# First iteration of a normed product with k outermost over all four weight pieces

## The chip, the cores and the metric

The kernel runs on one NeuronCore of a Trainium2 chip. Its engines are TensorE (PE: matmuls, with PEld for the loads of their stationary operand), VectorE (DVE), ScalarE (ACT), GpSimd (POOL) and SyncE (SP, which issues DMAs here). The metric is the time of one execution on the device in microseconds (us), the median of several runs.

## The reference

The reference runs two blocks of two layers each over 256 tokens of width 1024; the first block also carries 256 context tokens, so its moving operand has 512 columns until the context is no longer needed. Each layer is a half-weighted SwiGLU feed-forward, a mixer and a second feed-forward, all behind an RMS norm. In the first block scale, shift and gate of each norm come from a product of the conditioning vector with a weight called ada.

```
h = _rmsnorm_2(x, ffn_pre_norm[l])
x = x + 0.5 * _swiglu_2(h, ffn_pre_w_gate[l], ffn_pre_w_up[l], ffn_pre_w_down[l])
h = _rmsnorm_2(x, mix_norm[l])
x = x + _retention_dilated_mixer(h, ab_w_in[l // 2], ab_w_out[l // 2])   # or _gla_mixer
h = _rmsnorm_2(x, ffn_post_norm[l])
x = x + 0.5 * _swiglu_2(h, ffn_post_w_gate[l], ffn_post_w_up[l], ffn_post_w_down[l])
# _swiglu_2: (silu(h @ wg) * (h @ wu)) @ wd, hidden width 2816
```

The mixers are windowed attention and differential attention in the first block, retention with dilated attention and gated linear attention in the second.

## The kernel before

Everything is held transposed: the model width lies on the partitions in 8 tiles (index k), the tokens are the columns. A weight piece is a block of 1024 x 128 of a weight matrix, 512 KB in float32, which is loaded into one of four buffers `raw`. To keep float32 accuracy the weight is split into a high part WH (ScalarE, line 1054, rounded to a shorter format) and the rest WL (VectorE, line 1324). The input is split in the same way into XH and XL. For each k, a piece takes three matmuls: WH with XH (line 671), WH with XL (672), WL with XH (673). One piece is 8 x 3 = 24 matmuls.

A product is a `Gemm`. The kinds that the change touches are "up" (gate and up weights of a feed-forward, pieces in the order gate, up, gate, up) and "proj" (the input projection of a mixer). One iteration of such a product works on four pieces, j = b = 0 to 3, into four PSUM banks. ScalarE reads banks 0 and 2 (SiLU for "up", line 1070; a copy for "proj", line 1073), VectorE reads banks 1 and 3 (the product with the SiLU, line 1399, or a copy, line 1402).

The order of work is written out by hand, engine by engine, and held together by semaphores. The ones that matter here: `piece_done` counts pieces that TensorE has finished, `split_done` counts WL written, `act_bank` and `dve_bank` count banks that were read, `n_low` counts k tiles of the normed input that are ready. WH of the next use of buffer j waits for `piece_done` of the piece that lies in it (line 1053); WL waits for WH; the next piece waits for WL (line 676 and what follows). In the order of ScalarE and VectorE, the refill of buffer j comes after the evacuation of bank j in the same iteration. SyncE's load of `raw` waits for the split that frees `raw`, so it runs a round ahead.

There are fifteen such products, and in each the first iteration is written apart (`fresh_pieces`); the rest is a hardware loop in which `piece` runs one piece after the other. Twelve have a norm right ahead of them, whose k tiles arrive one by one. Three take an input that an earlier product has used already: those that begin in the trace at 800.08, 1332.33 and 1541.53 us. The moving operand has 512 columns in seven products (beginning at 78.53, 459.18, 754.00, 800.08, 1134.78, 1332.33 and 1541.53 us) and 256 in eight (1514.71, 1769.89, 1982.30, 2182.96, 2395.51, 2596.09, 2795.52 and 3005.29 us). In the products of the first feed-forwards, VectorE also computes dot products of the rows of ada (line 1342) between its other work.

Of the kernel before, what the change touches and what calls it, by code (L numbers as in the profile page):

```python
# [148 lines left out]
def build(nc, A):  # L149
    ctx = ExitStack()  # L150
    with ctx:
# [489 lines left out]
        def _(pe):  # L641
# [5 lines left out]
            def ada_piece(g, i, j, b):  # L647


                pe.wait_ge(split_done, i * g.n + (g.p0 + j + 1))  # L650
                if b == 0 and (g.a0 > 0 or not isinstance(i, int)):
                    pe.wait_ge(ada_rows, i + g.a0)
                for k in range(2):
                    c = c4[:, 2 * b + k, :]
                    nc.tensor.matmul(bank[7][0:4, :], c, wide(WH, j % 4)[:, k, :], start=(b == 0 and k == 0), stop=False)
                    last = nc.tensor.matmul(bank[7][0:4, :], c, wide(WL, j % 4)[:, k, :], start=False, stop=(b == 3 and k == 1))
                last.then_inc(piece_done, 1)

            def ada_turn(g, i):

                pe.wait_ge(ada_rows, i + (g.a0 + 1))
                if g.a0 > 0 or not isinstance(i, int):
                    pe.wait_ge(ada_out, i + g.a0)
                for c in range(4):
                    last = nc.tensor.matmul(bank[6][:, 2 * c:2 * c + 2], sums[:, c * P:(c + 1) * P], fold[:, :], start=True, stop=True)
                last.then_inc(ada_turned, 1)

            def three(g, j, b, k, start, stop):
                high, low = g.rhs(k + (DT * (b % 3) if g.down else 0), g.t)
                o = (bank[4 + (b // 3 if g.down else b) % 2] if g.kind == "res" else bank[b])[:, 0:g.t]  # L670
                nc.tensor.matmul(o, WH[:, j % 4, k, :], high, start=start, stop=False)  # L671
                nc.tensor.matmul(o, WH[:, j % 4, k, :], low, start=False, stop=False)  # L672
                return nc.tensor.matmul(o, WL[:, j % 4, k, :], high, start=False, stop=stop)  # L673

            def piece(g, i, j, b, first):
                a = b % 2
                pe.wait_ge(split_done, i * g.n + (g.p0 + j + 1))
                d, part = (b // 3, b % 3) if g.down else (b, 0)
                final = part == 2 or not g.down
                if g.kind == "res":  # L680
                    if part == 0:
                        pe.wait_ge(res_done, 4 * i + (g.r0 + d + 1))
                else:
                    pe.wait_ge(dve_bank if a else act_bank, 2 * (g.e0 + i) + (1 + b // 2))
                for k in range(g.depth(j)):
                    if first and g.kind == "res" and d == 0:
                        pe.wait_ge(*g.ready(k + DT * part))
                    last = three(g, j, b, k, k == 0 and part == 0, k == g.depth(j) - 1 and final)
                last.then_inc(piece_done, 1)

            def fresh_pieces(g, group):

                for k in range(DT):
                    for n, (j, b) in enumerate(group):
                        if k == 0:
                            pe.wait_ge(split_done, g.p0 + j + 1)
                            pe.wait_ge(dve_bank if b % 2 else act_bank, 2 * g.e0 + (1 + b // 2))
                        if n == 0:
                            pe.wait_ge(*g.ready(k))
                        last = three(g, j, b, k, k == 0, k == DT - 1)  # L700
                        if k == DT - 1:
                            last.then_inc(piece_done, 1)

            def square_sum(n, at, slot=None):

                pe.wait_ge(sq_ready, at + (DT * n["i"] + 1))
                nc.tensor.matmul(bank[6][:, 0:n["t"]], ones_d[:, :], sq[:, at % 2 if slot is None else slot, 0:n["t"]],  # L707
                                 start=slot is None and at == 0, stop=slot is None and at == DT - 1).then_inc(sq_sum, 1)

            def gemm(g):  # L710
                def turn(i, first):
                    tile = 0
                    for j, (kind, b) in enumerate(g.order):
                        if kind == "w":
                            piece(g, i, j, b, first)
                            if g.norm and (b % 3 == 2 or not g.down):
                                if tile or not first:
                                    square_sum(g.norm, g.tiles * i + tile - 1, None if first else (tile - 1) % 2)
                                tile += 1
                        else:  # L720
                            ada_piece(g, i, j, b)
                    if g.kind == "ada":
                        ada_turn(g, i)
                if g.kind in ("up", "proj"):
                    fresh_pieces(g, [(j, b) for j, (_, b) in enumerate(g.order)][:3])
                    piece(g, 0, 3, 3, True)
                else:
                    turn(0, True)
                with pe.Fori(1, g.iters) as i:
                    turn(i, False)  # L730
                if g.norm:
                    square_sum(g.norm, DT - 1)
# [290 lines left out]
            for kind, what in steps:  # L1023
                if kind == "gemm":
                    gemm(what)
                elif kind == "norm":
                    norm_sums(what)
                elif kind == "mix":
                    mixes[what]()
# [756 lines left out]
```

## Time and profile before

| | us |
|---|---|
| median of 3 runs (3205.24 to 3214.29) | 3205.74 |
| the profiled execution | 3212.98 |
| its span | 3211.1 |
| TensorE matmuls busy | 2961.3 (92%) |
| TensorE weight loads busy | 2582.4 (80%) |
| VectorE busy | 1749.3 (54%) |
| ScalarE busy | 1236.8 (39%) |

A profile's times count from the start of the span. Weight loads overlap matmuls. The matmuls are pipelined: one of 256 columns is shown as 0.28 us long, but the next starts earlier, so the rate is read from the starts. The granted clock is a share of TensorE's full 2.4 GHz; it has two levels, 1.00 and 0.50.

### The profile page before, as it was taken

The numbers are of one execution on the slowest core, as the hardware profiler recorded it, in microseconds if no ns is written. First come the engines' busy times: TensorE is split into PE (matmuls) and PEld (weight loads), VectorE is DVE, ScalarE is ACT, GpSimd is POOL, SyncE is SP. The second block draws the span as 40 slices with busy tenths as digits, with TensorE's granted clock in tenths as the row PEclk, the third lists the DMA queues.
The fourth block names the chain that finished last, engine by engine and source line by source line (L and its number), as shares of the span: only waits on it lengthen the run. The fifth ranks groups of instructions, "written<-read, shape, count | busy, mean of one in ns | idle before, by whom it ended". The sixth has DMA issues, their size and how long they took to land.

```text
span 3211.1 us, 46476 instructions
## 1 busy us (share of the span) xinstructions
PE 2961.3 (92%) x17472; PEld 2582.4 (80%) x17472; DVE 1749.3 (54%) x2676; ACT 1236.8 (39%) x1794; POOL 88.4 (3%) x160
## 2 busy tenths in 40 slices
PE   5999999999999999998977998999699999986998
PEld 2888776777888778877856998999479999985898
DVE  5877344336775287624355655555545555543554
ACT  4332223333222243322234554544335455433453
POOL 0000001000000000000000000000000000000000
PEclk8999999789999999999998998999779999995999
DMA  6565222003664256432311554555116555540454
GB/s 238 169 193 191 91 76 87 1 21 113 202 194 142 89 152 195 151 94 80 119 39 47 164 179 130 184 177 191 52 53 191 178 168 179 153 157 0 138 181 127
DMA packets 119314, 424.12 MB, mean 132 GB/s; under 512 B 13408, under 2 KB 14448, under 8 KB 119072
## 3 DMA queue, kind: packets, MB, share of 16 engines
q1 hardware_dynamic: 98496, 350.27, 34.7%
q0 software_dynamic: 19664, 71.23, 7.1%
q8 instruction: 78, 1.28, 0.2%
q10 hardware_dynamic: 1040, 1.05, 0.1%
q14 instruction: 36, 0.29, 0.0%
HBM read 421.45 MB, written 1.05 MB: 132 GB/s over the span
## 4 chain that ended last, share of the span: by engine, by line
PE 88%; DVE 6%; ACT 3%; issue 2%; DMA 1%; POOL 0%; DVEq 0%; ACTq 0%; POOLq 0%
PE bank L671 26%; PE bank L672 26%; PE bank L673 26%; PE bank L707 2%; PE bank L868 2%; PE bank L854 1%; DVE rstd L1447 1%; ACT d_s L1154 1%; DVE d_s L1526 1%; PE bank L769 1%; PE bank L833 1%; PE bank L836 0%; PE bank L788 0%; DVE tn L1555 0%; DVE tn L1455 0%
## 5 line engine op out<-in xcount | busy, mean ns | idle before, releaser
L671 PE MATMUL bank<-XH,WH 128*128 128x256 f32 (+1 forms) x3776 | 1234.6, 327 | 72.4 <-DVE XL L1464 40.0
L1324 DVE TENSOR_TENSOR WL<-raw,WH 128x1024 fp32r<-128x1024 f32 (+1 forms) x684 | 820.2, 1201 | 830.7 <-ACT WH L1054 827.4
L672 PE MATMUL bank<-XL,WH 128*128 128x256 f32 (+1 forms) x3776 | 1224.9, 324 | 0.0
L673 PE MATMUL bank<-XH,WL 128*128 128x256 f32 (+1 forms) x3776 | 1223.8, 324 | 0.0
L1054 ACT ACTIVATE WH<-raw 128x1024 fp32r<-128x1024 f32 (+1 forms) x684 | 706.0, 1037 | 1003.6 <-PE bank L673 976.2
L671 PEld LDWEIGHTS bank<-XH,WH 128*128 128x128 f32 x3776 | 732.3, 194 | 136.0 <-issue 70.6
L672 PEld LDWEIGHTS bank<-XL,WH 128*128 128x128 f32 x3776 | 732.5, 194 | 54.3 <-issue 1.4
L673 PEld LDWEIGHTS bank<-XH,WL 128*128 128x128 f32 x3776 | 731.6, 194 | 53.8
L671 PE MATMUL bank<-HH,WH 128*128 128x256 f32 (+1 forms) x1408 | 469.0, 333 | 0.0
L673 PE MATMUL bank<-HH,WL 128*128 128x256 f32 (+1 forms) x1408 | 456.4, 324 | 0.0
L672 PE MATMUL bank<-HL,WH 128*128 128x256 f32 (+1 forms) x1408 | 456.2, 324 | 0.0
L1342 DVE CUSTOM_DVE_ANT_0 a_prod<-a_rows,c_all 128x1024 bf16<-128x1024 f32 x248 | 302.9, 1221 | 4.3
L672 PEld LDWEIGHTS bank<-HL,WH 128*128 128x128 f32 x1408 | 265.5, 189 | 28.6 <-issue 4.3
L671 PEld LDWEIGHTS bank<-HH,WH 128*128 128x128 f32 x1408 | 265.5, 189 | 28.4 <-issue 4.3
L673 PEld LDWEIGHTS bank<-HH,WL 128*128 128x128 f32 x1408 | 265.2, 188 | 24.2
L1070 ACT ACTIVATE sg<-bank 128x256 f32<-128x256 f32 (+1 forms) x176 | 81.4, 463 | 366.1 <-PE bank L673 366.0
L1431 DVE TENSOR_TENSOR HL<-tn,HH 128x256 f32 (+3 forms) x176 | 91.8, 522 | 117.3 <-ACT HH L1095 117.3
L1399 DVE TENSOR_TENSOR tn<-sg,bank 128x256 f32<-128x256 f32 (+1 forms) x176 | 91.4, 519 | 47.0 <-PE bank L673 47.0
L707 PE MATMUL bank<-sq,ones_d 128*128 128x256 f32 (+1 forms) x224 | 87.9, 487 | 18.7 <-ACT sq L1090 11.6
L1095 ACT ACTIVATE HH<-tn 128x256 f32 (+3 forms) x176 | 86.2, 490 | 47.3 <-DVE tn L1399 47.3
L628 POOL DMA_DIRECT2D a_rows<-in_ada_t x124 | 65.7, 530 | 1035.3 <-DVE a_acc L1342 1035.3
L1411 DVE SCALAR_TENSOR_TENSOR xT<-bank,gates,xT 128x256 f32<-128x256 f32 x80 | 35.8, 480 | 99.3 <-PE bank L673 99.3
(297 smaller groups left out, 1720.8 us busy)
## 6 DMA issues: line engine op xcount, KB each, us to landing
a_rows<-in_ada_t POOLq DMA_DIRECT2D x124, 512.0 KB, 3.8
raw<-in_ffn_w_gate SPq DMA_DIRECT2D x88, 512.0 KB, 3.5
raw<-in_ffn_w_up SPq DMA_DIRECT2D x88, 512.0 KB, 4.2
raw<-in_ffn_w_down SPq DMA_DIRECT2D x64, 512.0 KB, 3.5
raw<-in_ffn_pre_w_gate SPq DMA_DIRECT2D x44, 512.0 KB, 3.5
raw<-in_ffn_pre_w_up SPq DMA_DIRECT2D x44, 512.0 KB, 3.8
raw<-in_ffn_post_w_gate SPq DMA_DIRECT2D x44, 512.0 KB, 3.5
raw<-in_ffn_post_w_up SPq DMA_DIRECT2D x44, 512.0 KB, 3.6
```

The source lines that it names most:

```text
L628: pool.dma_start(a_rows[:, t % 2, :].rearrange("p (k n) -> p k n", k=DT), at("ada_t", t)).then_inc(ada_in[t % 2], 16)
L671: nc.tensor.matmul(o, WH[:, j % 4, k, :], high, start=start, stop=False)
L672: nc.tensor.matmul(o, WH[:, j % 4, k, :], low, start=False, stop=False)
L673: return nc.tensor.matmul(o, WL[:, j % 4, k, :], high, start=False, stop=stop)
L707: nc.tensor.matmul(bank[6][:, 0:n["t"]], ones_d[:, :], sq[:, at % 2 if slot is None else slot, 0:n["t"]], start=slot is None and at == 0, ...
L1054: nc.scalar.activation(WH[:, b, 0:g.depth(j), :], raw[:, b, 0:g.depth(j), :], ACTF.Copy).then_inc(h_done, 1)
L1070: nc.scalar.activation(sg[:, b // 2, 0:t], bank[b][:, 0:t], ACTF.Silu).then_inc(act_bank, 1)
L1095: nc.scalar.activation(HH[:, bass.ds(f, 1), 0:g.t], hf[:, half:half + 1, 0:g.t], ACTF.Copy).then_inc(hid_high, 1)
L1324: nc.vector.tensor_tensor(WL[:, b, 0:d, :], raw[:, b, 0:d, :], WH[:, b, 0:d, :].bitcast(F32), ALU.subtract).then_inc(split_done, 1)
L1342: nc.vector.tensor_tensor_reduce(out=a_prod[:, :], in0=a_rows[:, b % 2, :], in1=c_all[:, half, :], scale=1.0, scalar=0.0, op0=ALU.mult, op ...
L1399: nc.vector.tensor_tensor(hf[:, half, 0:t], sg[:, half, 0:t], bank[b][:, 0:t], ALU.mult).then_inc(dve_bank, 1)
L1431: nc.vector.tensor_tensor(HL[:, bass.ds(f, 1), 0:g.t], hf[:, half:half + 1, 0:g.t], HH[:, bass.ds(f, 1), 0:g.t].bitcast(F32), ALU.subtract ...
```

## The change

In the first iteration of an "up" or "proj" product the kernel before hands three of the four pieces to `fresh_pieces`, which goes through the k tiles and, for each of them, through the pieces; the fourth piece then runs alone through its eight k tiles. The changed kernel hands over all four.

```
                 if g.kind in ("up", "proj"):
-                    fresh_pieces(g, [(j, b) for j, (_, b) in enumerate(g.order)][:3])
-                    piece(g, 0, 3, 3, True)
+                    fresh_pieces(g, [(j, b) for j, (_, b) in enumerate(g.order)])
                 else:
                     turn(0, True)
```

The function that takes them is unchanged:

```
def fresh_pieces(g, group):
    for k in range(DT):
        for n, (j, b) in enumerate(group):
            if k == 0:
                pe.wait_ge(split_done, g.p0 + j + 1)
                pe.wait_ge(dve_bank if b % 2 else act_bank, 2 * g.e0 + (1 + b // 2))
            if n == 0:
                pe.wait_ge(*g.ready(k))
            last = three(g, j, b, k, k == 0, k == DT - 1)
            if k == DT - 1:
                last.then_inc(piece_done, 1)
```

The order of the other engines is the same. On TensorE, the start of the first feed-forward's product, from the third piece's first matmul on, stood like this before (WH, WL: weight parts; XH, XL: input parts; the names in brackets are the semaphores waited for):

```order
L671 MATMUL bank<-XH,WH 128x512 [waits act_bank,split_done]
L672 MATMUL bank<-XL,WH 128x512
L673 MATMUL bank<-XH,WL 128x512
L671 MATMUL bank<-XH,WH 128x512 [waits n_low]
L672 MATMUL bank<-XL,WH 128x512
```

Now it reads:

```order
L671 MATMUL bank<-XH,WH 128x512 [waits act_bank,split_done]
L672 MATMUL bank<-XL,WH 128x512
L673 MATMUL bank<-XH,WL 128x512
L671 MATMUL bank<-XH,WH 128x512 [waits dve_bank,split_done]
L672 MATMUL bank<-XL,WH 128x512
L673 MATMUL bank<-XH,WL 128x512
L671 MATMUL bank<-XH,WH 128x512 [waits n_low]
```

The fourth piece's first three matmuls, with their waits for a bank and for WL, have moved from behind the three pieces' 72 matmuls to a place behind nine.

At the end of the same iteration, from the third piece's last three matmuls on, the order before was this; the fourth piece begins with its waits and goes on for 24 matmuls, of which three are shown:

```order
L671 MATMUL bank<-XH,WH 128x512
L672 MATMUL bank<-XL,WH 128x512
L673 MATMUL bank<-XH,WL 128x512
L671 MATMUL bank<-XH,WH 128x512 [waits dve_bank,split_done]
L672 MATMUL bank<-XL,WH 128x512
L673 MATMUL bank<-XH,WL 128x512
```

Now, from the same place on, the fourth piece has three matmuls left, and the loop over the other iterations follows (L684 is the wait for the weights of its first piece):

```order
L671 MATMUL bank<-XH,WH 128x512
L672 MATMUL bank<-XL,WH 128x512
L673 MATMUL bank<-XH,WL 128x512
L671 MATMUL bank<-XH,WH 128x512
L672 MATMUL bank<-XL,WH 128x512
L673 MATMUL bank<-XH,WL 128x512
L728 UNCONDITIONAL_BRANCH
L728 ISA
L684 ISA [waits split_done]
L671 MATMUL bank<-XH,WH 128x512 [waits act_bank]
```

Between the first piece's last matmul and the wait for the next weights of its buffer, there stood 6 + 24 matmuls; now there stand 9.

## Rows read from the trace of the kernel before

**Rows 1.** The page: busy time and share by engine; chain that ended last.
```profile
PE 2961.3 (92%) x17472; PEld 2582.4 (80%) x17472; DVE 1749.3 (54%) x2676; ACT 1236.8 (39%) x1794; POOL 88.4 (3%) x160
...
PE 88%; DVE 6%; ACT 3%; issue 2%; DMA 1%; POOL 0%; DVEq 0%; ACTq 0%; POOLq 0%
```

**Rows 2.** List of waits of TensorE: total us, times, longest us.
```profile
PE bank L671 <- DVE XL L1464: 40.0, 8, 7.2
...
PE bank L671 <- DVE XL L1468: 23.2, 6, 3.9
```

**Rows 3.** Timeline, TensorE, product at 1769.89: start, us, engine, line, [idle before].
```profile
1769.89 0.55 PE L671 MATMUL bank<-XH,WH 128*128 128x256 f32 x1 [4.03 <-DVE XL L1464]
...
1779.14 0.28 PE L673 MATMUL bank<-XH,WL 128*128 128x256 f32 x1
...
1782.86 0.28 PE L671 MATMUL bank<-XH,WH 128*128 128x256 f32 x1
```

**Rows 4.** Timeline, VectorE, the same product.
```profile
1769.25 0.48 DVE L1464 SCALAR_TENSOR_TENSOR XL<-tn,mods,XH 128x256 fp32r<-128x256 f32 x1 [0.18 <-ACT XH L1133]
...
1770.18 0.48 DVE L1464 SCALAR_TENSOR_TENSOR XL<-tn,mods,XH 128x256 fp32r<-128x256 f32 x1
...
1780.83 1.23 DVE L1324 TENSOR_TENSOR WL<-raw,WH 128x1024 fp32r<-128x1024 f32 x1 [4.92 <-ACT WH L1054]
...
1782.30 1.22 DVE L1324 TENSOR_TENSOR WL<-raw,WH 128x1024 fp32r<-128x1024 f32 x1
...
1783.92 1.23 DVE L1324 TENSOR_TENSOR WL<-raw,WH 128x1024 fp32r<-128x1024 f32 x1
```

**Rows 5.** Timeline, ScalarE, the same product.
```profile
1779.46 0.38 ACT L1070 ACTIVATE sg<-bank 128x256 f32<-128x256 f32 x1 [2.78 <-PE bank L673]
1779.74 2.00 ACT L1054 ACTIVATE WH<-raw 128x1024 fp32r<-128x1024 f32 x2
```

**Rows 6.** Timeline, TensorE, products at 754.00 and 800.08.
```profile
771.29 0.39 PE L673 MATMUL bank<-XH,WL 128*128 128x512 f32 x1
...
778.32 0.39 PE L671 MATMUL bank<-XH,WH 128*128 128x512 f32 x1
...
800.08 0.39 PE L671 MATMUL bank<-XH,WH 128*128 128x512 f32 x1
```

**Rows 7.** Timeline, VectorE, the same two products.
```profile
773.30 1.23 DVE L1324 TENSOR_TENSOR WL<-raw,WH 128x1024 fp32r<-128x1024 f32 x1 [8.13 <-ACT WH L1054]
...
777.45 1.22 DVE L1324 TENSOR_TENSOR WL<-raw,WH 128x1024 fp32r<-128x1024 f32 x1
...
798.28 1.22 DVE L1324 TENSOR_TENSOR WL<-raw,WH 128x1024 fp32r<-128x1024 f32 x1
...
802.42 1.22 DVE L1324 TENSOR_TENSOR WL<-raw,WH 128x1024 fp32r<-128x1024 f32 x1
```

**Rows 8.** Timeline, all engines, start of the product at 1332.33.
```profile
1332.33 0.39 PE L671 MATMUL bank<-XH,WH 128*128 128x512 f32 x1
...
1333.68 1.22 DVE L1324 TENSOR_TENSOR WL<-raw,WH 128x1024 fp32r<-128x1024 f32 x1 [0.26 <-ACT WH L1054]
```

**Rows 9.** Timeline, TensorE, product at 1514.71.
```profile
1523.16 0.39 PE L671 MATMUL bank<-XH,WH 128*128 128x256 f32 x1 [0.29 <-DVE XL L1464]
...
1524.87 0.39 PE L671 MATMUL bank<-XH,WH 128*128 128x256 f32 x1 [0.37 <-DVE XL L1464]
```

**Rows 10.** Stretches: from:to, length, busy by engine (count), granted clock, DMA share.
```profile
771.00:800.00 29.00, 29.00 (x130) 24.02 (x129) 26.49 (x39) 10.71 (x14) 3.17 (x6) 1.00 0.64 204
...
1769.70:1773.00 3.30, 3.11 (x14) 3.14 (x15) 3.16 (x9) 1.52 (x3) 0.00 (x0) 0.50 0.00 0
1670.00:1684.00 14.00, 8.04 (x48) 4.98 (x48) 8.85 (x30) 6.32 (x19) 0.00 (x0) 1.00 0.00 1
600.00:609.00 9.00, 7.06 (x51) 5.24 (x50) 4.96 (x14) 3.29 (x7) 0.00 (x0) 1.00 0.00 0
609.20:615.80 6.60, 6.60 (x31) 5.66 (x31) 1.45 (x3) 2.16 (x4) 0.00 (x0) 0.50 0.00 0
```

## The prediction

> **What bounds the kernel now.** I read the page's shares and its chain of waits first: TensorE's matmuls are busy 92% of the span and hold 88% of the chain [rows 1]. Every product of the block is a run of matmuls on that chain, so a microsecond in which TensorE waits inside a product is a microsecond of the whole. Second, the list of waits, for what the fifteen first iterations wait for. Matmuls of line 671 wait for the normed input (XL) 8 + 6 = 14 times [rows 2]. Twelve products stand right behind a norm, and each waits once, for its first k tile; the other two waits are in one product, at 1514.71 us. So in eleven of the twelve TensorE, once started, never waits for a k tile with three pieces under way. Third, the timeline of one such product (moving width 256): in the fence of VectorE, XL of one k tile comes 0.93 us after the one before (1769.25, 1770.18) [rows 4], while nine matmuls at 0.120 us need 1.08 us (spacing: 1779.14 to 1782.86 is 31 matmuls) [rows 3]. The input comes faster than even three pieces use it; a fourth has no waiting time to fill.
>
> **The change part by part.** Matmuls, weight loads and their number stay. A first iteration was 72 matmuls k outermost and then 24 of the fourth piece; now it is 96 k outermost. The cost of those 96 is the same 96 spacings.
>
> *The gain.* Only the product at 1514.71 us has waits between k tiles: 0.29 and 0.37 us idle [rows 9], each with the 0.28 - 0.12 = 0.16 us in which the last matmul before it still drains [rows 3]: 0.98 us. With twelve matmuls per k tile it should go: **-1.0 us**.
>
> *The new wait behind the first iteration.* The four weight buffers come free piece by piece, and refilling one is a chain: evacuate or SiLU on ScalarE, WH on ScalarE, WL on VectorE, then the first matmul. Before, pieces 0 to 2 ended together, and the fourth piece's 24 matmuls covered the chain. Now all four end together and the cover is gone. The old trace shows the same chain after the three pieces, so I take its length from there.
> At width 256, product at 1769.89 us: the last matmul of piece 0 starts 1779.14 and ends 1779.42 [rows 3]. SiLU starts 1779.46, WH 1779.74 (two in 2.00 us) [rows 5], WL 1780.83 and ends 1782.06 [rows 4], 2.64 us after piece 0. From the end of a VectorE write to the matmul that waits for it the norm shows 1769.73 to 1769.89, 0.16 us [rows 3, 4]. So the second iteration can start at +2.80. Without a wait it would start ten spacings after the start of piece 0's last matmul (three matmuls each for pieces 1 to 3 stand between), at 1.20 - 0.28 = +0.92. The wait is 1.88 us. Is piece 1 late after it? Its WL ends 1783.52, +4.10, and it is wanted at 2.80 + 24 x 0.120 = +5.68; piece 2 is ready at +5.73 (1785.15), wanted at +8.56. One wait, then none. Eight products have this width: 8 x 1.88 = **15.0 us**.
> At width 512, product at 754.00 us: the spacing is (778.32 - 771.29) / 31 = 0.227 us and piece 0 ends 771.29 + 0.39 = 771.68 [rows 6]. WL ends 774.53 [rows 7], +2.85, so the start is at +3.01 instead of 2.27 - 0.39 = +1.88: 1.13 us. Piece 1 is ready at 778.67, +6.99, wanted at 3.01 + 5.45 = +8.46. Seven products: 7 x 1.13 = **7.9 us**. Bounds: the chain can't be shorter than its two engine steps, 1.0 + 1.23 us, which leaves 1.3 and 0.35 us (13 in all); were TensorE's start after a loop branch slower by as much again as the 0.16 us seen, 2 us more.
>
> *The new wait at the start of a product with no norm ahead.* There are three (800.08, 1332.33, 1541.53 us). Piece 3's weights are now wanted after nine matmuls, instead of after 72. At 1332.33 that is 1334.37; WL is written from 1333.68 for 1.22 us [rows 8], so the matmul starts 1335.06: 0.7 us. I take the same for 1541.53 (an estimate): together **1.4 us**.
> At 800.08 VectorE is behind: from the first WL at 773.30 on it works without a break, also on the dot products of the ada rows (26.49 of 29 us busy, the first 2.3 us idle) [rows 7, 10]. Its order of work does not depend on TensorE here, so I keep its times relative to the end of piece 0 (771.68): piece 2 of the product ready at 799.50, +27.82, piece 3 at 803.64, +31.96. Before, the product began at 800.08, +28.40 [rows 6], and wanted piece 3 late. Now it would begin at 3.01 + 96 x 0.227 = +24.80, want piece 2 at +26.16 and wait until 27.98 (1.82 us), then piece 3 at +28.66 and wait until 32.12 (3.46 us): **5.3 us**. What is queued behind that wait is all of TensorE; ScalarE and VectorE only get ahead. If VectorE's dots were moved earlier by idle time I don't see, this term falls to 0.7.
>
> *The clock.* After the long idle before a norm, matmuls run at the lower of the two levels for a while: from 1769.70 to 1773.00 us the granted clock is 0.50 (1.2 GHz) [rows 10], and the 65 matmuls from 1769.89 to 1779.14 take 9.25 us where 65 x 0.120 = 7.8, so 1.45 us are lost. The double wait at 800.08 is of that size, so I add **1.5 us** there. For waits of 1.9 us between dense matmuls the trace has no row; the nearest are mixers. In the differential attention, TensorE is busy 8.04 of 14.00 us and the clock stays 1.00; in the windowed attention it is busy 7.06 of 9.00 us at 1.00, and then 6.6 us run at 0.50 [rows 10]. I take the first, because a product's matmuls fill the array with 256 to 512 columns like the scores there, and keep the second as a rival.
> The Trainium skill (TensorE: Matmul & The Clock Gate, "A second HAM failure mode: psum-queue depth-cycling") says that a matmul loop that pauses often for short times between its groups swings between the levels. By that rule most of the fifteen waits would cost 1.45 us more. The rows bear it out once and contradict it once.
>
> *Sum.* -1.0 + 15.0 + 7.9 + 1.4 + 5.3 + 1.5 = +30.1 us. The profiled execution took 3212.98 us (span 3211.1 and 1.9 around it), 0.2% over the median of 3205.74; it would become 3243, and the median **3236 us**. Nothing takes it back later: after each product TensorE is again what the chain runs through. ScalarE, VectorE and SP keep their order, and SP's weight loads for the second iteration wait for splits that were made long before.
>
> **The rivals.**
> *Each wait pulls the clock down.* For it: the windowed attention row. Against: the differential attention row, and the waits are 1.1 us in seven places. If it happens in all of the eight narrow products and half of the wide ones, 12 x 1.45 = 17 us come on top: 3253; with longer spells at the lower level up to 3260.
> *The norm, not TensorE, sets the pace of the first iterations (other side).* Then the fourth piece fills waits: at most 21 matmuls per product move in front of the last k tile, 21 x 0.120 = 2.5 us in eight and 21 x 0.227 = 4.8 us in the four wide ones behind a norm, 39 us gained against the 31 us of new costs: 3198, not slower. It decides from a k tile that comes later than the nine matmuls of the one before, 1.08 us at width 256. For it: the two waits of rows 9. Against: rows 2 and the 0.93 us step.
> *The waits are absorbed.* If the second iterations or the down products waited for something else anyway (weights, hidden parts), a later start would be free: 3206. Against: no row of line 671 waiting for WL is in the list of waits of rows 2, and the matmuls run from 1779.14 to 1782.86 without a gap.
> *The change doesn't act.* In TensorE's order the fourth piece's first matmul does stand behind the third's, with its two waits, so I give this nothing.
>
> **How the numbers follow.** Forecast as summed: 0.79, its own range 3220 (the lower bounds of the chains, and the 800.08 term at 0.7) to 3245 (all of it plus a few clock spells). Clock rival: 0.14. Waits absorbed: 0.05. Norm-bound: 0.02. What a measurement here can tell from no change is about 0.3%, 9.6 us. The forecast and the clock rival are slower by more than that, except some 0.02 of the forecast's low tail; absorbed is within; norm-bound is split between within and faster. Slower 0.91, same 0.08, faster 0.01. The range 3220 to 3256 leaves out the absorbed and norm-bound cases and the top of the clock rival.
>
> **What would show it.** In the new profile each of the fifteen products should show a wait of line 671 for WL (line 1323 then) at its second iteration, near 1.9 us at width 256 and 1.1 us at 512, and three products a wait for WL at their start, the one in the second half of the ada part above 3 us. The waits for XL should fall from 14 to 12. I am wrong if the waits for WL are few or short; if the granted clock falls behind each of them; or if the spacing of matmuls across four pieces is not the 0.120 and 0.227 us of three.

## The result, and the profile after

The changed kernel takes 3243.79 us in the median of 7 runs (3226.98 to 3247.44), the kernel before 3205.74 us in the median of 7 runs on the same chips (3198.62 to 3218.92). The ratio is 1.0091, with a 95% interval of 1.0064 to 1.0119: 29 us slower, between 21 and 38. The two medians alone lie 38 us apart, because the runs of each kernel fall into two groups some 15 us apart, and the median stands in the upper group after the change and in the lower one before. The profiled executions differ by 32.0 us in span, 3211.1 to 3243.1.

TensorE does the same work: 2962.7 us busy in place of 2961.3 [rows 1]. What is new is in the list of waits of TensorE after the change (columns as in [rows 2]; the lines have moved up by one behind line 722):

```profile
PE bank L671 <- DVE XL L1463: 39.4, 6, 7.2
PE bank L671 <- DVE WL L1323: 26.1, 19, 3.2
...
PE bank L671 <- DVE XL L1467: 23.2, 6, 3.9
```

The waits for the normed input have gone from 14 to 12, one for each norm. Line 671 now waits 19 times for WL, where it never did: once in each of the fifteen products at the second iteration, and four times at the starts of the three products with no norm ahead (two of them in one product).

The product that began at 1769.89 us begins at 1790.83 now. Its timeline on TensorE, which answers to [rows 3], from the last matmul of piece 0 to the last of piece 3 and the first of the second iteration:

```profile
1803.80 0.28 PE L673 MATMUL bank<-XH,WL 128*128 128x256 f32 x1
...
1804.88 0.28 PE L673 MATMUL bank<-XH,WL 128*128 128x256 f32 x1
...
1806.85 0.38 PE L671 MATMUL bank<-XH,WH 128*128 128x256 f32 x1 [1.69 <-DVE WL L1323]
```

ScalarE and then VectorE in the same place (to [rows 4, 5]):

```profile
1796.34 1.28 ACT L1069 ACT_TABLE_LOAD   x1
1804.12 0.38 ACT L1069 ACTIVATE sg<-bank 128x256 f32<-128x256 f32 x1 [6.49 <-PE bank L673]
1804.40 1.99 ACT L1053 ACTIVATE WH<-raw 128x1024 fp32r<-128x1024 f32 x2
```

```profile
1805.48 1.22 DVE L1323 TENSOR_TENSOR WL<-raw,WH 128x1024 fp32r<-128x1024 f32 x1 [8.64 <-ACT WH L1053]
```

The reader sees the chain of the old trace again, step by step: piece 0 ends at 1804.08, SiLU, WH, WL until 1806.70, the matmul 0.15 us later, 2.77 us after piece 0. Only the cover is missing: piece 3's last matmul starts 1.08 us after piece 0's, and then TensorE has nothing. From start to start the gap is 1806.85 - 1804.88 = 1.97 us, 0.12 of it the usual spacing, so the wait costs 1.85 us. The next matmul starts 0.22 us later (1807.07), not 0.12: starting again costs another 0.1 us. (ScalarE's table load, the first of its rows, is long over here; it matters in one of the experiments.)

The product that began at 800.08 begins at 804.70. Its two waits at the start, on TensorE (to [rows 6]):

```profile
807.76 0.50 PE L671 MATMUL bank<-XH,WH 128*128 128x512 f32 x1 [1.53 <-DVE WL L1323]
...
811.90 0.80 PE L671 MATMUL bank<-XH,WH 128*128 128x512 f32 x1 [3.18 <-DVE WL L1323]
```

And the granted clock (third column from the right) around them, and in two narrow products whose waits of 1.85 and 2.05 us lie in the stretch (to [rows 10]):

```profile
806.00:812.80 6.80, 2.09 (x6) 1.29 (x6) 6.76 (x9) 0.65 (x2) 1.06 (x2) 0.81 0.77 258
812.80:829.00 16.20, 16.20 (x64) 13.13 (x64) 2.10 (x6) 0.00 (x0) 0.53 (x1) 0.87 0.25 84
...
1802.00:1812.00 10.00, 8.31 (x70) 8.11 (x69) 6.05 (x8) 6.57 (x9) 0.00 (x0) 1.00 0.37 110
...
2020.00:2036.00 16.00, 14.11 (x118) 13.91 (x118) 11.57 (x15) 11.91 (x17) 0.00 (x0) 1.00 0.61 203
```

In the first two stretches TensorE is busy 2.09 of 6.80 us and then runs partly at the lower level; in the last two it stays at the upper one through the wait. From 811.90 to 817.09 us, behind the double wait, the granted clock is 0.50. Behind the waits at the second iteration of all fifteen products the granted clock is 1.00.

### The profile page after: what moved, and what is told of

Same layout as the page of the kernel before. It is cut to its first block, busy times and chain, and to the rows that moved or that the text cites. A ratio compares the mean times of both kernels' runs of the same rounds, so it can differ in the third digit from the quotient of the medians.

```text
span 3243.1 us, 46476 instructions
## 1 busy us (share of the span) xinstructions
PE 2962.7 (91%) x17472; PEld 2581.4 (80%) x17472; DVE 1748.4 (54%) x2676; ACT 1235.4 (38%) x1794; POOL 88.4 (3%) x160
## 3 DMA queue, kind: packets, MB, share of 16 engines
q1 hardware_dynamic: 98496, 350.27, 34.5%
q8 instruction: 78, 1.28, 0.2%
## 4 chain that ended last, share of the span: by engine, by line
PE 65%; DVE 5%; ACT 3%; issue 2%; ACTq 0%; DVEq 0%
PE bank L671 20%; PE bank L673 20%; PE bank L672 20%; PE bank L707 1%; DVE WL L1323 1%; ACT d_s L1153 1%; DVE rstd L1446 1%; DVE d_s L1525 1%; PE bank L768 1%; ACT WH L1053 1%; PE bank L787 0%; DVE tn L1554 0%; PE bank L778 0%; PE bank L1015 0%; PE bank L1011 0%
```

## The experiments

Three explanations stood against each other: lost cover (the refill of the weight buffers has no matmuls left to hide behind), interleaving (four accumulations over four banks are slow by themselves), and pace (the norm decides how fast a first iteration can go). In what follows "wait" is the gap from start to start of two matmuls less the usual spacing of 0.12 or 0.227 us. Each ratio is to the kernel before, which was run again beside the experiment: its median was 3209.69 us beside the first three and the one with two pieces, and 3212.32 us beside the other three. Code is cut to the lines that matter, against the changed kernel if nothing else is said.

**Only the twelve products behind a norm.** A product is `normed` here when a norm step, or the start of a mixer behind one, is the last thing ahead of it.

```
-fresh_pieces(g, [(j, b) for j, (_, b) in enumerate(g.order)])
+all_four = [(j, b) for j, (_, b) in enumerate(g.order)]
+if g.normed:
+    fresh_pieces(g, all_four)
+else:
+    fresh_pieces(g, all_four[:3])
+    piece(g, 0, 3, 3, True)
```

> Four pieces k outermost only in the twelve products right behind a norm; the other three keep three pieces and then one. Theory (lost cover: the refill of the weight buffers has nothing left to hide behind): twelve waits for WL at the second iteration, 1.8 to 2.1 us at width 256 (eight) and 1.0 to 1.2 us at 512 (four), none at the start of a product, less the 1.0 us gained in the product with late k tiles: 15.1 + 4.5 - 1.0 = 18.6 us over the kernel before, about 3227 us for a median of 3208. Rival (interleaving over four banks itself is slow): the loss goes with the number of products, 12 of 15 of 29 us = 23 us, and shows as a wider spacing of matmuls, not as waits.

Measured: 3222.62 us, ratio 1.0040 (1.0018 to 1.0063). TensorE's list of waits (its line 671 is 672 here):

```profile
PE bank L672 <- DVE XL L1469: 39.4, 6, 7.2
PE bank L672 <- DVE XL L1473: 23.2, 6, 3.9
PE bank L672 <- DVE WL L1329: 19.2, 13, 1.9
```

Twelve waits of 1.76 to 2.06 us (256) and 1.02 to 1.21 us (512) as expected, and a thirteenth that was not: 1.70 us at the start of the product at 796 us, which has its three pieces back. The product before it, of two iterations, now reaches it earlier relative to VectorE, whose dot products don't get faster; so the third piece is late. By the trace the terms are 15.1 + 4.5 + 1.7 - 1.0 = 20.3 us, and the twelve products and the one at 796 us are 20.9 us longer up to their 121st matmul. The ratio says 13 us, with 20 at the end of its interval. Times outside the edit can hide part of it: from the second product's 121st matmul to the third product, with the windowed attention between them and nothing changed, the profiled execution takes 252.8 us at a mean granted clock of 0.88, the kernel before 266.0 us at 0.83.

**Only the three products without a norm.** Against the run before:

```
-if g.normed:
+if not g.normed:
```

> Four pieces k outermost only in the three products without a norm ahead. Theory (lost cover): at 800 us two waits at the start (1.7 and 3.3 us), some 2.7 us at the lower clock level behind them and 1.1 us at the second iteration, 8.8 in all; at 1332 us 0.6 + 1.0 and at 1541 us 0.6 + 1.2 us: 12.2 us over the kernel before, the waits for XL staying at 14. Rival (interleaving itself): 3 of 15 of 29 us = 6 us, spread evenly over the three.

Measured: 3222.58 us, ratio 1.0038 (1.0019 to 1.0057). The waits at the second iterations are 1.11, 1.02 and 1.21 us, at the starts 1.57, 0.59 and 0.57 us. The start of the first, at 800.60 us, was expected as 1.7 + 3.3 us with 2.7 us of lower clock behind it: a miss of mine. With three pieces in the product ahead, that product ends later relative to VectorE, there is one wait in place of two, and the granted clock stays at 1.00 from the product's first matmul to its 121st:

```profile
804.21 0.50 PE L672 MATMUL bank<-XH,WH 128*128 128x512 f32 x1 [1.41 <-DVE WL L1329]
```

```profile
800.60:830.75 30.15, 27.79 (x122) 22.38 (x121) 13.45 (x22) 7.20 (x9) 1.60 (x3) 1.00 0.37 118
```

So the start of this product costs 1.6 us if it alone is changed, 1.7 if the one ahead of it alone is, and 5.0 plus the clock if both are. The waits come to 6.1 us, and with the slower matmuls just behind them the three products are 7.0 us longer up to their 121st matmul, at the lower end of the interval. That the ratio's 12 us are the 12.2 expected is luck; what its other 5 us are is not settled. The waits for XL are 15, not 14: the product at 1520 us has three between k tiles where it had two.

**Four pieces, but with the tail piece by piece.** k tiles 0 to 3 of four pieces k outermost, then each piece's last four k tiles on their own.

```
-def fresh_pieces(g, group):
+def fresh_pieces(g, group, split=DT):
...
-for k in range(DT):
-    for n, (j, b) in enumerate(group):
+order = [(k, n, j, b) for k in range(split) for n, (j, b) in enumerate(group)]
+order += [(k, n, j, b) for n, (j, b) in enumerate(group) for k in range(split, DT)]
+for k, n, j, b in order:
...
+fresh_pieces(g, all_four, 4)
```

> In the twelve products behind a norm: four pieces k outermost for k tiles 0 to 3, then each piece finishes its k tiles 4 to 7 alone, one piece after the other; the other three products as in the kernel before. Theory (lost cover): 36 matmuls stand again between the end of piece 0 and the next use of its buffer, 4.3 us at width 256 and 8.2 us at 512, more than the 2.8 and 3.0 us of the refill: no wait of line 671 for WL, and the time is that of the kernel before less 1.0 us (waits for XL 12 in place of 14), ratio 0.9997. Rival (interleaving itself): half of the interleaving stays, so some 10 us of loss.

Measured: 3213.82 us, ratio 1.0011 (0.9992 to 1.0031). No wait for WL is left in line 671 (672 here):

```profile
PE bank L672 <- DVE XL L1471: 40.7, 8, 7.2
...
PE bank L672 <- DVE XL L1475: 23.2, 6, 3.9
```

Half of the first iteration is interleaved over four banks and no loss can be told from noise. The end of the interval would still allow the rival's 10 us (1.0031), but the spacing of the changed kernel does not: from 1803.80 to 1804.88 us above, nine matmuls over four banks take 1.08 us, the usual 0.12 each. And in its two products at 1347.07 and 1558.93 us the first 96 matmuls take 23.55 and 23.69 us up to the start of the next, in place of 21.76 and 21.79, and 1.61 and 1.77 of that are waits. So interleaving is out. The two extra waits for XL (1.09 and 0.60 us) are in the product whose k tiles come late, since piece 0 wants k tiles 6 and 7 sooner; there the expected gain of 1.0 us did not come.

**The same with a tail of two k tiles.** `fresh_pieces(g, all_four, 6)`.

> In the twelve products behind a norm: four pieces k outermost for k tiles 0 to 5, then each piece does its k tiles 6 and 7 alone; the other three as in the kernel before. Theory (lost cover): 18 matmuls stand between the end of piece 0 and the next use of its buffer, nine more than in the change. At width 256 each wait for WL shrinks by 9 x 0.12 = 1.08 us, from 1.76 to 2.05 down to 0.7 to 1.0 us; at 512 by 2.04 us, so those of 1.02 to 1.21 us vanish: eight waits, 6.5 us in all, time before + 5.5 us (ratio 1.0017). Rival (interleaving itself): three quarters of the loss of the change stays whatever the cover, some 20 us.

Measured: 3218.61 us, ratio 1.0021 (1.0003 to 1.0039). The eight narrow products wait 0.68 to 0.98 us at the second iteration, each 1.07 or 1.08 us less than in the change (nine matmuls), and the four wide ones not at all; 6.5 us in all. One more wait for WL, of 0.82 us, is at the start of the product behind the two-iteration one, as in the first experiment, and one for XL, of 0.61 us, in the product with late k tiles. The wait shrinks by just the cover that is given back.

| matmuls from piece 0's end to the next use of its buffer | wait at 256 | wait at 512 |
|---|---|---|
| 9 (the change) | 1.76 to 2.05 | 1.02 to 1.21 |
| 18 | 0.68 to 0.98 | 0 |
| 30 (before), 36 | 0 | 0 |

**Refill first.** The changed kernel, with ScalarE's order turned round for buffer 0.

```
+if j == 0 and g.kind in ("up", "proj"):
+    high(*four_on(g, i, j, after))
 if g.kind == "up" and b % 2 == 0:
     act.wait_ge(piece_done, q + (j + 1))
     nc.scalar.activation(sg[:, b // 2, 0:t], bank[b][:, 0:t], ACTF.Silu).then_inc(act_bank, 1)
...
-if four_on(g, i, j, after):
+if four_on(g, i, j, after) and not (j == 0 and g.kind in ("up", "proj")):
     high(*four_on(g, i, j, after))
```

> The changed kernel, with one exchange on ScalarE: the refill of buffer 0 (WH) stands ahead of the evacuation of bank 0 in each iteration. Theory (the wait is the refill chain): the chain gets shorter by what the evacuation took of it, 0.28 us at width 256 and 0.49 us at 512, so the fifteen waits shrink to 1.5 to 1.8 us and to 0.5 to 0.7 us, 8 x 0.28 + 7 x 0.49 = 5.7 us less than the change. Rival (TensorE waits for the bank, not for the weights): the bank is read later by 1.05 us, and the waits grow.

Measured: 3226.39 us, ratio to the kernel before 1.0064 (1.0041 to 1.0087). Half right. In eight of the fifteen products the waits fall as expected, so the chain sets them: in the mixers' projections from 1.95 to 1.58 us (256; the one at 1518 us from 1.76 to 1.55) and from 1.21 to 0.63 us (512), and in three wide products with a SiLU (at 83, 794 and 1334 us) to 0.59 to 0.63 us. In the five narrow products with a SiLU they are 1.93 us in place of 1.85 to 2.05, because TensorE then waits for the bank. ScalarE and TensorE there:

```profile
1788.43 1.06 ACT L1053 ACTIVATE WH<-raw 128x1024 fp32r<-128x1024 f32 x1 [6.20 <-PE bank L673]
1789.51 1.28 ACT L1071 ACT_TABLE_LOAD   x1
1790.80 0.38 ACT L1071 ACTIVATE sg<-bank 128x256 f32<-128x256 f32 x1
```

```profile
1791.24 0.39 PE L671 MATMUL bank<-XH,WH 128*128 128x256 f32 x1 [1.77 <-ACT sg L1071]
```

A table load of 1.28 us stands in the open between WH and SiLU; in the change's rows above, the load was made at 1796.34 us, while ScalarE waited for the piece, and SiLU starts 0.04 us after the piece. So the rival holds in those products, for a reason that neither theory had. In two wide products with such a load the waits grew: at 745 us, where a second load stands ahead of WH, from 1.02 to 2.61 us, and at 1135 us from 1.11 to 1.18. All fifteen waits are 21.2 us, against 22.9 in the change: 1.7 us less, not 5.7. The ratio is too near to the change's to tell the two apart.

**Two pieces.** Two pieces k outermost, then two alone.

```
-fresh_pieces(g, [(j, b) for j, (_, b) in enumerate(g.order)])
+fresh_pieces(g, [(j, b) for j, (_, b) in enumerate(g.order)][:2])
+piece(g, 0, 2, 2, True)
+piece(g, 0, 3, 3, True)
```

> All fifteen products: two pieces k outermost, then two pieces alone. Theory (TensorE is never short of k tiles, because its first k tiles run at the lower clock level and it starts with a lag): at width 256 no wait between k tiles in the seven products with a norm of that width; at 512 at most two short ones of under 0.5 us per product; only in the product at 1514 us, whose k tiles come every 1.71 us, waits at most k tiles, about 2.5 us more than before: +2.5 to +5 us over the kernel before, no wait for WL. Rival (the norm sets the pace): every product behind a norm loses by the narrower group, 6 to 12 matmuls each at 0.12 to 0.23 us behind the last k tile, 15 to 25 us in all.

Measured: 3210.70 us, ratio 1.0007 (0.9988 to 1.0026). No product waits between k tiles beyond the first, except the one at 1508 us, whose 120 first matmuls take 20.67 us in place of 18.18. Elsewhere even two pieces use a k tile no faster than the norm delivers it, given the slow start; pace is out.

**TensorE kept busy ahead of the norm's products.** The kernel before, with filler matmuls.

```
+def keep_busy(n, g):
+    count = 7 if not n["last"] else (27 if n["t"] == 2 * S else 14)
+    pe.wait_ge(split_done, g.p0 + 1)
+    for _ in range(count):
+        nc.tensor.matmul(bank[7][:, :], WH[:, 0, 0, :], wide(WH, 0)[:, 0, :], start=True, stop=True)
...
+    if n["mode"] == "split":
+        keep_busy(n, next(w for s, w in steps[step_at[0]:] if s == "gemm"))
```

> The kernel before, with idle time of TensorE ahead of each normed product filled by matmuls of 512 columns whose result nobody reads (bank 7; 27 of them where the norm has 512 columns, 14 where it has 256, 7 in the two norms whose squares are summed beside). Nothing of the computation is left out. Theory (the start of each normed product runs at the lower clock level because TensorE has been idle, which also gives the first iteration its lag behind the norm): the granted clock stays 1.00 at the starts, the 52 us at the lower level in the twelve products fall to 10 us or less and some 20 us are gained, ratio 0.993 to 0.995; k tiles still come faster (0.93 us) than nine matmuls use them (1.08 us), so no new waits at width 256. Rival (the norm then sets the pace): waits for XL between k tiles appear in every product and take the gain back, ratio 1.000.

Measured: 3193.81 us, ratio 0.9948 (0.9925 to 0.9971): faster than both kernels. The stretches of the product that was at 1769.89, here at 1762.50, before and after its first matmul:

```profile
1758.40:1762.40 4.00, 3.30 (x15) 2.36 (x13) 3.40 (x6) 1.38 (x3) 0.00 (x0) 1.00 0.51 142
1762.50:1768.20 5.70, 5.70 (x47) 5.70 (x48) 5.34 (x13) 3.24 (x7) 0.00 (x0) 1.00 0.01 3
```

The fillers run until just before the first k tile and the clock stands at 1.00 from the first matmul on, where the kernel before had 0.50 for 3.3 us. Over the twelve products the time at the lower level falls from 51.4 to 8.8 us (what remains is the first feed-forward and the one at 1973 us, where the seven fillers end 5.6 and 2.3 us ahead of the product); half of the difference is 21 us. The spans differ by 19.1 us; the twelve products themselves are 16.6 us shorter up to their 121st matmul, and by the ratio the gain is 17. At full speed three pieces still wait for no k tile, at either width, except in the product with late k tiles, which gives its gain back with six waits of about 0.5 us.

## Why the prediction was right

**The wait behind the first iteration** was foreseen as 1.88 us in eight products and 1.13 us in seven. Measured: 1.76 to 2.05 and 1.02 to 1.21, in sum 15.1 and 7.8 us against 15.0 and 7.9. What made this possible is that the old trace held the very chain, covered; only the cover had to be counted. The experiments with a tail show that it is cover. The step from the end of a VectorE write to the matmul that waits for it was taken as 0.16 us; it is 0.14 to 0.15 in twelve of the nineteen waits and 0.06 in seven, and in those seven the wait comes out some 0.1 us under the forecast.

**The starts without a norm.** 1.4 us for two of them: 0.59 + 0.57. For the one at 800.08, 1.82 and 3.46 us: 1.69 and 3.34. That VectorE keeps its times relative to the end of piece 0 was an assumption; the new trace bears it out (pieces 2 and 3 are ready 27.81 and 31.95 us behind the end of piece 0; 27.82 and 31.96 were forecast), and the first two experiments show what the prediction did not say, that this term belongs to two neighbouring products together.

**The clock** behind that double wait was put at 1.5 us and took 2.7 (the first 96 matmuls and their waits take 30.57 us in place of 21.76, of which the waits are 1.69 + 3.34 + 1.11; some 0.2 of the 2.7 are the slower matmuls just behind a wait). The row it was sized from has 3.3 us at the lower level and a single idle time ahead of it, not two with a few matmuls between; here the matmuls ran at the lower level for 5.2 us. That is the term that was too small.

**The gain** of 1.0 us came: both waits of [rows 9] are gone.

**The sum** of the steps as measured is 15.1 + 7.8 + 5.0 + 1.2 + 2.7 - 1.0 = 30.8 us against 30.1 forecast; the interval of the ratio holds it. It leaves something out. Up to their 121st matmul the fifteen products are together 34.5 us longer. Of the other 3.7 us, some 2 are the slower matmuls behind the waits, which the prediction put at nothing ("the same 96 spacings"), and the rest goes with the time at the lower level at the starts behind a norm, 55.6 us in place of 51.4. The rest of the span, where nothing was changed, is 2.5 us shorter: 3.6 longer ahead of the first changed product, 6.1 shorter behind it, most of that in the mixers. There the same instructions take a different time in each execution: the stretch with the windowed attention takes 256.1 us in the run with a tail of two at a granted clock of 0.87, and 266.4 us in the run with three products at 0.82. So the size of the step was well forecast, but an agreement within 1 us is luck. The median of 3243.79 us is 8 us over the forecast 3236 for the reason given with the result, near the end of the forecast's own range of 3220 to 3245.

**The rivals.** The clock rival fell: behind the isolated waits the granted clock stays at 1.00, so the differential attention was the right row of [rows 10] to go by. The reason given for it was weak, though: score matmuls of 512 columns are in both rows (12 in the stretch from 1670, 8 in the one from 600), so this choice came out right in part by luck. The rule of the Trainium skill that was weighed there (TensorE: Matmul & The Clock Gate, "A second HAM failure mode: psum-queue depth-cycling") does not show in this change: fourteen products pause once, or twice some 20 us apart, and keep the upper level; only the double pause loses it. The rule speaks of frequent pauses, which these are not, so the change does not test it. The pace rival fell with the two-piece run. Nothing was absorbed.

## What to carry to other kernels

When work is interleaved so that all its parts finish together, ask what was hidden behind the part that used to finish last: here the refill of the first buffer, 2.8 us long, had been covered by 30 matmuls, of which nine are left. An interleaved order is of use only as far as the consumer waits for its input between steps; look for those waits first, and if there is none, keep the staggered finish. Interleaving the early steps and staggering the last ones keeps the cover, and where the engine starts at the lower clock, as here behind each norm, filler work ahead of the start was worth more than any of the orders tried.

## What the runs showed that was not expected

A single wait of up to 2.05 us among dense matmuls left the granted clock at 1.00, in all the narrow products; two waits of 1.7 and 3.3 us with three matmuls between them were followed by 5.2 us of matmuls at the lower level. In the run with the refill first, a single wait of 2.61 us left the clock at 1.00 too, and two of 0.99 and 3.35 us did not. Whether it is the pair or the longer wait that counts is not shown. A wait can be hidden in a neighbour's timing: the same start cost 1.6, 1.7 or 5.0 us according to which of two adjacent products was changed. Moving a SiLU behind a copy on ScalarE brought a table load of 1.28 us into the open. Starting again behind a wait cost some 0.1 us beyond the wait. And the stretch with the windowed attention, where nothing had been changed, varied by more than 10 us between executions along with its granted clock, as much as some of the experiments are to show.
